# Moving the early output units and their side work within the last head of a gated recurrence

**Profile.** The page is one execution under the profiler, slowest core; times in us unless marked ns, Lnnn a source line. Parts: engine busy times, 40 slices in busy tenths (PEclk is TensorE's granted clock), DMA queues, the critical chain, the costliest instruction groups (busy, mean ns, idle before and its releaser), DMA issues.

```text
span 1852.3 us, 31521 instructions
## 1 busy us (share of the span) xinstructions
PE 1787.3 (96%) x13510; PEld 1525.6 (82%) x13510; DVE 1163.6 (63%) x1938; ACT 681.5 (37%) x1008; POOL 73.0 (4%) x140
## 2 busy tenths in 40 slices
PE   5999999999999999999999999999899999999997
PEld 4999999999888788888888888878555888888885
DVE  4467668666887766426663356486554698487485
ACT  4333434443432433213331233343775343243232
POOL 0000000000110000000000000000442000000000
PEclk9999999999999999999999999999999999999999
DMA  7221222122211233223323332222000232323222
GB/s 304 103 82 58 92 92 93 59 69 92 84 44 35 80 114 114 100 105 114 114 92 109 118 116 80 86 69 77 12 1 24 69 102 88 106 91 103 91 98 107
DMA packets 47882, 166.17 MB, mean 90 GB/s; under 512 B 4992, under 2 KB 7424, under 8 KB 47744
## 3 DMA queue, kind: packets, MB, share of 16 engines
q1 hardware_dynamic: 47744, 164.16, 25.5%
HBM read 162.05 MB, written 2.10 MB: 89 GB/s over the span
## 4 chain that ended last, share of the span: by engine, by line
PE 89%; DVE 7%; ACT 2%; issue 1%; DMA 1%; POOL 0%; DVEq 0%; SPq 0%; ACTq 0%
PE slot L458 31%; PE slot L447 9%; PE slot L449 8%; PE slot L448 8%; PE slot L964 4%; PE slot L965 4%; PE slot L966 4%; PE MB L515 3%; PE MA L619 2%; PE MA L965 2%; PE MA L964 2%; PE MA L966 2%; PE slot L917 2%; PE MB L884 1%; PE slot L894 1%
## 5 line engine op out<-in xcount | busy, mean ns | idle before, releaser
L1439 DVE TENSOR_TENSOR WL<-WR,WH 128x1024 fp32r<-128x1024 f32 (+1 forms) x205 | 248.5, 1213 | 207.3 <-ACT WH L1019 206.4
L1019 ACT ACTIVATE WH<-WR 128x1024 fp32r<-128x1024 f32 (+1 forms) x206 | 215.9, 1049 | 385.3 <-DMA WR<-in_w 385.3
L447 PE MATMUL slot<-HH,WH 128*128 128x384 f32 (+2 forms) x816 | 290.8, 356 | 12.3 <-DVE HL L1583 4.3
L449 PE MATMUL slot<-HH,WL 128*128 128x384 f32 (+2 forms) x816 | 281.2, 345 | 0.0
L448 PE MATMUL slot<-HL,WH 128*128 128x384 f32 (+2 forms) x816 | 281.1, 345 | 0.0
L458 PE MATMUL slot<-HH,WH 128*128 128x256 f32 (+1 forms) x816 | 214.3, 345 | 2.8 <-DVE ACC L1872 1.6
L458 PE MATMUL slot<-HH,WL 128*128 128x256 f32 (+1 forms) x816 | 210.9, 340 | 0.0
L458 PE MATMUL slot<-HL,WH 128*128 128x256 f32 (+1 forms) x816 | 208.6, 338 | 0.0
L447 PEld LDWEIGHTS slot<-HH,WH 128*128 128x128 f32 x816 | 154.1, 189 | 31.7 <-issue 10.8
L458 PEld LDWEIGHTS slot<-HH,WH 128*128 128x128 f32 x816 | 150.4, 189 | 28.1 <-issue 9.1
L458 PEld LDWEIGHTS slot<-HL,WH 128*128 128x128 f32 x816 | 154.0, 189 | 18.1
(11 more groups left out here) (243 smaller groups left out, 2986.4 us busy)
## 6 DMA issues: line engine op xcount, KB each, us to landing
WR<-in_w SPq DMA_DIRECT2D x198, 512.0 KB, 3.5
ada_raw<-in_ada SPq DMA_DIRECT2D x80, 512.0 KB, 4.6
AD<-in_ada SPq DMA_DIRECT2D x6, 1024.0 KB, 18.2
X<-in_x SPq DMA_DIRECT2D x4, 768.0 KB, 8.7
WR<-in_w SPq DMA_DIRECT2D x8, 384.0 KB, 3.0
ada_raw<-in_ada SPq DMA_DIRECT2D x2, 1024.0 KB, 13.2
out<-Y SPq DMA_DIRECT2D x8, 256.0 KB, 2.2
Y<-in_masks SPq DMA_DIRECT2D x1, 512.0 KB, 18.3
```

The source lines that it names most:

```text
L447: mm(SLOT[s][:, po], WH[w % NB][:, k, :], hi[:, k, to], start=(k == 0), stop=False)
L449: last = mm(SLOT[s][:, po], WL[w % NB][:, k, :], hi[:, k, to], start=False, stop=(k == kn - 1))
L1019: go(WH[t % NB][:, 0:depth(t), :], WR[t % NB][:, 0:depth(t), :], ACT.Copy).then_inc(w_hi_done, 1)
L1439: tt(WL[t % NB][:, 0:k, :], WR[t % NB][:, 0:k, :], WH[t % NB][:, 0:k, :].bitcast(F32), ALU.subtract).then_inc(w_split, 1)
```

**Old kernel.**

- time, median of 3 runs: 1854.11 us (1853.13 to 1857.95)
- profiled execution: time, span: 1854.11 us, 1852.3 us
- TensorE matmul busy: 1787.3 us, 96%
- VectorE busy: 1163.6 us, 63%
- ScalarE busy: 681.5 us, 37%
- GpSimd busy: 73.0 us, 4%
- chain that ended last: PE 89%, DVE 7%, ACT 2%, issue 1%, DMA 1%

**Computes.**

```python
def hgrn2_mixer(xc, xl, w_in, lb, norm_g, w_out, need_ctx):
...
    def readout(o, gate):
        b_, s, _ = o.shape
        o = rms_norm(o.reshape(b_, s, HG_HEADS, HG_DV), norm_g).reshape(b_, s, HG_WIDTH)
        return (o.astype(xl.dtype) * jax.nn.silu(gate)) @ w_out

    s0 = jnp.zeros((2, bsz, HG_HEADS, HG_DK, HG_DV), F32)
    sh, pd, gate_c = project(xc)
    o_c, s_ctx = bidir_chunk_scan(gla_chunk_step, s0, sh, pd)
    sh, pd, gate_l = project(xl)
    o_l, _ = bidir_chunk_scan(gla_chunk_step, s_ctx, sh, pd)
    out_c = readout(from_chunks(o_c), gate_c) if need_ctx else None
    return out_c, readout(from_chunks(o_l), gate_l)

def reference(...):
...
        xl = xl + g1 * ol
```

**Change tried.** The units are taken in another order (tiles 0 and 1 in turn by chunk), and at other places between the levels; `head_spread` comes ahead of the scores of level 1; the last level has no units between the `ada` steps. On ScalarE the copies of all six heads come before `key_copies`, and weight splits move. On VectorE the residual of tiles 0 and 1 comes at the end of level 1, later ones and the weight splits at other levels, and `head_out(6)` ahead of the take of level 1. No computation is added or removed.

```diff
@@ -712,37 +712,33 @@
 
             def last_head_step(b):
 
-                key_value(1 - b, 1)
+                key_value(1 - b, 3)
                 out_units(3)
                 outputs(1 - b)
                 level_scores(b, -1)
                 out_units(2)
                 head_sums()
                 level_scores(b, 0)
-                out_units(7)
+                out_units(2)
+                head_spread()
+                out_units(2)
                 level_scores(b, 1)
-                head_spread()
-                out_units(6)
+                out_units(4)
                 pe.wait_ge(y_ready, head.now())
                 head.add()
                 value_turn(b)
-                level_scores(b, 2)
-                out_units(5)
-                level_scores(b, 3)
+                for n in range(2, 5):
+                    level_scores(b, n)
+                    out_units(4)
                 pe.wait_ge(v_ready, head.now())
+                level_scores(b, 5)
                 ada_pair(0)
                 out_units(4)
-                level_scores(b, 4)
-                out_units(3)
+                level_scores(b, 6)
                 ada_pair(2)
-                level_scores(b, 5)
-                out_units(1)
                 ada_turn()
-                out_units(3)
-                level_scores(b, 6)
-
-            units = [(0, 0), (1, 0), (0, 1), (1, 1)] + [(0, k) for k in range(2, EARLY)] + [(1, k) for k in range(2, EARLY)]
-            units += [(t, k) for t in range(2, KC) for k in range(EARLY)]
+
+            units = [(t, k) for k in range(EARLY) for t in range(2)] + [(t, k) for t in range(2, KC) for k in range(EARLY)]
 
             def out_units(n):
 
@@ -793,14 +789,14 @@
                 head_step(0, 1)
             last_head_step(1)
             out_units(1)
-            key_value(1, 3)
+            key_value(1, 2)
             out_units(3)
             outputs(1)
             out_units(2)
             head_sums()
-            out_units(3)
+            out_units(4)
             head_spread()
-            out_units(1)
+            out_units(4)
             assert not units
             tile.add(2)
             pe.wait_ge(early_lo, HEADS - 1)
@@ -1152,33 +1148,31 @@
             def last_head_step(b):
 
                 mix_keys(b, 0)
-                for h in range(2):
+                for h in range(EARLY):
                     head_hi(h)
                 key_copies()
-                for h in range(2, EARLY):
-                    head_hi(h)
                 split_high(T_HGO + 2)
                 output_copies()
                 head_std()
                 mix_keys(b, 1)
-                split_high(T_HGO + 3)
                 mix_keys(b, 2)
                 head.add()
                 value_copy(b)
+                split_high(T_HGO + 3)
                 head_hi(EARLY)
+                mix_keys(b, 3)
                 split_high(T_HGO + 4)
-                mix_keys(b, 3)
-                split_high(T_HGO + 5)
                 mix_keys(b, 4)
                 mix_keys(b, 5)
-                split_high(T_HGO + 6)
-                ada_copy()
+                split_high(T_HGO + 5)
                 mix_keys(b, 6)
                 scores.add()
+                ada_copy()
+                split_high(T_HGO + 6)
                 split_high(T_HGO + 7)
                 key_copies()
+                output_copies()
                 split_high(T_HGO + 8)
-                output_copies()
                 head_std()
                 split_high(T_HGO + 9)
 
@@ -1763,38 +1757,39 @@
                 decayed_queries(b)
                 states(1 - b)
                 diagonal(b)
+                split_low(T_HGO + 2)
                 head.add()
                 take(LEVELS)
-                split_low(T_HGO + 2)
                 for n in range(LEVELS):
                     merge_keys(b, n)
                     merge_queries(b, n, taken.now() + 1)
                     if n == 1:
-                        early_residual(1)
+                        head_out(6)
                     take(n)
-                    if n == 1:
-                        head_out(6)
-                    if n in (0, 2, 3, 4):
-                        early_residual(n)
                     merge_totals(b, n)
                     if n == 0:
                         head_rstd()
-                    if n in (1, 2, 3):
-                        split_low(T_HGO + 2 + n)
-                    if n == 5:
-                        split_low(T_HGO + 6)
-                        rows.add()
-                        ada_add(j0)
-                early_residual(5)
+                    if n == 1:
+                        early_residual(0)
+                        early_residual(1)
+                    if n in (2, 3, 5):
+                        split_low(T_HGO + (0, 0, 3, 4, 0, 5)[n])
+                    if n in (3, 4):
+                        early_residual(n - 1)
+                rows.add()
+                ada_add(j0)
+                early_residual(4)
+                split_low(T_HGO + 6)
                 split_low(T_HGO + 7)
                 states(b)
-                early_residual(6)
+                early_residual(5)
                 split_low(T_HGO + 8)
                 head_rstd()
+                early_residual(6)
+                head_out(7)
+                mixer_lo(TOK, HEADS - 1)
                 split_low(T_HGO + 9)
-                head_out(7)
                 early_residual(7)
-                mixer_lo(TOK, HEADS - 1)
 
             def final_residual():
```

**Predicted.** The prediction took TensorE, busy for 96% of the span, to bound the kernel, so only its waits could change the time. It summed 3.3 + 5.9 + 2 + 2 - 1 = 12 us to 1866 us, range 1861 to 1870.

**Effect.** The kernel now needs 0.81% more time.

| | before | after |
|---|---|---|
| time, median | 1855.43 us | 1870.11 us |
| ratio, 95% interval | | 1.0081 (1.0067 to 1.0093) |
| profiled execution: time, span | 1854.11 us, 1852.3 us | 1872.3 us, 1870.5 us |
| TensorE matmul busy | 1787.3 us | 1795.4 us |
| VectorE busy | 1163.6 us | 1166.1 us |

The changed kernel is slower by 0.81%, 15.0 us of 1855.43 (interval 12.4 to 17.3). The median is of four executions, one of which took 3543.0 us and is left out of the ratio; the twelve others on record lie between 1867.5 and 1872.6 us, with a median of 1870.3, so the profiled one, 1872.3 us, is among the slower of them.

A forecast was written before the change was run, and what follows sets the result against it.

The forecast's parts named there:

- `head_spread`, two units behind the scores of level 0, waits 3.3 us for the reciprocal: At `head_spread`: TensorE waits about 3.3 us, as VectorE needs about 5.4 us to the reciprocal and two units cover 2.2.
- The 13th unit, which opens tile 2, waits 5.9 us for the residual of tile 0: Behind the scores of level 1: TensorE waits about 5.9 us until VectorE's later `early_residual(0)` frees tile 0's slot.
- Later weight splits and the bare `ada_turn` cost 2 us: At later weight splits and `ada_turn` without units: may add 2 us, an estimate.
- Low clock behind the pauses costs 2 us: Behind each long TensorE pause: the clock can fall again, about 1.3 us each, an estimate; entered as 2 us.
- Removed waits return up to 1 us: TensorE's old waits that the new order removes: worth under 1 us, entered as minus 1.
- The way to the other side: If tile 0's evacuation and the reciprocal's finish are misjudged, without either wait smoother units leave 1853 us; chance of faster 0.03.

The follow-up runs named there:

- that last kernel: Changed kernel with `head_spread` behind the scores of level 1 again, residuals of tiles 0 and 1 and low part of tile 3's weights earlier: 1858.42 us, 1.0020.

**Why the prediction of a slower kernel was right, and its size too small.**

The change made the kernel 0.81% slower (1855.43 to 1870.11 us) because TensorE, which bounds the stage, was made to wait three times for work that it now asks for earlier or that VectorE's list now gives it later: 3.2 us for a reciprocal, 5.9 us until tile 0 had left its PSUM slot, and 2.7 us for the weights of tile 3; behind the two longest its clock was at the lower level. With `head_spread` put back, the residuals of tiles 0 and 1 and the low part of tile 3's weights made earlier, and the new order of the units kept, the kernel took 1858.42 us, 0.20% above the one before.

The prediction said 1866 us with 1861 to 1870, and 90% for slower. The direction held; the measured median lies 0.1 us above the range, and 4 us above the forecast. Point by point:

- *`head_spread`, two units behind the scores of level 0, waits 3.3 us for the reciprocal.* The trace has 3.2 us. With `head_spread` put back behind the next scores the wait was 0.5 us and the kernel took 1866.55 us, with an interval that overlaps the changed kernel's.
- *The 13th unit, which opens tile 2, waits 5.9 us for the residual of tile 0.* The trace has 5.9 us, made up as foreseen. With the two residuals alone put ahead of the query products, where VectorE had been idle, the kernel took 1864.75 us. This was the largest single loss.
- *Later weight splits and the bare `ada_turn` cost 2 us.* This term was too small: 2.7 and 0.4 us. Of the 2.7 us, about 1.6 are a collision that the prediction had not looked for. The two timelines after, of GpSimd and VectorE:

```profile
550.58 1.82 POOL L393 TENSOR_TENSOR HL<-Y,HH 128x768 fp32r<-128x768 f32 x1 [36.66 <-ACT HH L1146]
```
```profile
550.68 2.14 DVE L1673 TENSOR_TENSOR FD<-FD 128x96 f32<-128x96 f32 x2
552.74 0.95 DVE L1433 TENSOR_TENSOR WL<-WR,WH 128x768 fp32r<-128x768 f32 x1
```

  GpSimd makes the low part of head 6 from 550.58 to 552.40. VectorE's first small multiply for the totals, started 0.1 us later, lasts 1896 ns; the second, of the same shape, 322 ns. The weight split that TensorE needs stands right behind them. In the kernel before, GpSimd's instruction fell on a take and a residual, which read PSUM, and both kept their usual length. The Trainium skill, "SBUF — State Buffer", section "Who interferes with whom", says that a VectorE instruction with two SBUF inputs contends with a GpSimd instruction that reads SBUF, and that the port pair they share is an exclusive lock; the 1896 beside 322 ns agree. The change did not touch GpSimd's list; it moved what runs beside it. That moving this instruction would win the 1.6 us was not tried.
- *Low clock behind the pauses costs 2 us.* This term was too small as well. In the profiled execution it was about 5.5: the stretch grew by 17.2 us, of which TensorE's waits are 11.7 (3.2 + 5.9 + 2.7 + 0.4, less 0.5 of old waits that went). Four units took 6.31 us behind the longest pause, and 4.30 when that pause was filled with idle products. The prediction had taken 1.3 us for one pause from the pause of 3.7 us that the kernel had before, and entered 2 for two such pauses, where its own price gives 2.6. That price was too low already before: the window it read, 501 to 505 us, ends while the clock is still low (0.69 from 505 to 508 us), and from the end of that pause to the end of the first unit 3.99 us passed, against about 2.3 at full clock (an estimate from the trace after, where at a clock of 1.00 the same twelve transposes took 1.22 us and a unit 1.05). Behind the new pauses the cost came out as 2.8 (the 3.2 us pause) and 1.9 (the 5.9 us one); the remaining 0.8 lies behind the old pause, where the clock from 501 to 505 us was now 0.52, not 0.80; why it was lower there stays open. The Trainium skill, "TensorE: Matmul & The Clock Gate", Part 1, says that the default state is the throttled one and that activity releases it; the clock of 0.54 behind the pause and 1.00 with it filled agree. By times the clock's part is smaller and not settled: 15.0 us less 11.7 leaves 3.3, with an interval of 2.5 either way, and with both long pauses filled the kernel's 1868.49 us (1.0079) isn't told from the unfilled one's 1.0081. The profiled execution had one of the lowest clocks: the three executions of the changed kernel with a mean granted clock of 0.990 to 0.992 took 1867.51 to 1868.98 us, the nine at 0.986 to 0.988 took 1869.99 to 1872.6.
- *Removed waits return up to 1 us.* They returned 0.5 us: a wait of 0.33 us for weights, and 0.18 of the 0.80 us before the last products.
- *The way to the other side, in which the smoother order of the units leaves 1853 us without the waits.* The waits came; and without most of them the new order gave 1858.42 us, no gain. Waits of 4.1 us were left in it, 1.3 before, so what the order would give without any was not measured.

So the mechanism held, and two terms of its sum were mis-sized: the small waits (3.1 us, not 2) and the clock behind the pauses (about 5.5 us in the profiled execution and about 3 by the times, not 2).

**What to carry to other kernels.**

When work moves between the lists of engines that run in order, go through the bound engine's waits one by one and write down, for each, what its releaser must do first from the last event that it waits for itself: this gave 3.3 and 5.9 us, and the trace has 3.2 and 5.9. A buffer should be freed where the engine that frees it stands idle: here the residual needed only moving ahead of a wait of 5.8 us. Add to each pause of TensorE the slower clock behind it, as a range (here from nothing to 2.8 us), and look at what other engines will then run beside a list that has become critical.

**What the runs showed of the hardware that was not expected.**

- A pause of about 2.7 us was followed by a clock of 1.00 in the changed kernel, and by 0.57 with the two pauses ahead of it filled: two units took 1.3 us more. The same pause does not cost the same in every kernel.
- With `head_spread` put back, and the residuals of tiles 0 and 1 and the low part of tile 3's weights made earlier, pauses of only 0.51 and 1.11 us were left close together, and behind them the granted clock was still 0.77 from 534 to 541 us: four units took 1.4 us more.
- One float32 product of 128 rows by 256 columns shows as two matmuls and takes 0.44 us (13 in 5.77 us, 26 rows of the trace), so a filling counted by rows is twice as long as meant.
- VectorE's 96-column multiply of 0.32 us took 1.90 us beside one GpSimd subtraction of 1.82 us, and in that last kernel a 384-column one of 0.55 us took 2.22 beside the same subtraction.
